# A second projection in two passes over its weights, with the third layer norm between its jobs

**Profiler page.** The page is one execution under the profiler, slowest core; times in us unless marked ns, Lnnn a source line. Parts: engine busy times, 40 slices in busy tenths (PEclk is TensorE's granted clock), DMA queues, the critical chain, the costliest instruction groups (busy, mean ns, idle before and its releaser), DMA issues.

```text
span 2789.2 us, 42901 instructions
## 1 busy us (share of the span) xinstructions
PE 2687.9 (96%) x17140; PEld 2640.5 (95%) x17140; DVE 1242.2 (45%) x2019; ACT 588.7 (21%) x1067; POOL 946.4 (34%) x687
## 2 busy tenths in 40 slices
PE   6999799999999999999998999999999999999997
PEld 6999599999999999999998999999899999999997
DVE  7556554333333333452243888711523333333335
ACT  4000443000000000141022888601210000000002
POOL 3232032333333222352222666604422222222334
PEclk9999899999999999999999999987899999999998
DMA  4334310111111111126236444343211111111111
GB/s 161 97 99 111 122 45 28 57 46 46 46 46 46 46 49 50 46 84 191 77 84 166 107 107 109 88 149 127 70 46 46 46 46 46 46 46 46 46 46 63
DMA packets 119248, 210.77 MB, mean 76 GB/s; under 512 B 33924, under 2 KB 77316, under 8 KB 118821
## 3 DMA queue, kind: packets, MB, share of 16 engines
q1 hardware_dynamic: 88644, 171.64, 20.4%
q10 hardware_dynamic: 30432, 36.62, 4.5%
HBM read 168.84 MB, written 39.39 MB: 75 GB/s over the span
## 4 chain that ended last, share of the span: by engine, by line
PE 85%; DVE 6%; DMA 3%; ACT 2%; ACTq 2%; issue 1%; POOL 1%; DVEq 0%; POOLq 0%; SPq 0%
PE bank L1361 52%; PE bank L1501 17%; PE bank L1607 5%; PE bank L1417 3%; PE bank L1591 2%; DVE xl L972 2%; ACTq L831 1%; PE bank L1675 1%; PE bank L1578 1%; PE bank L1579 1%; PE bank L1637 1%; DMA k_split<-stage_l 1%; DMA q_split<-stage_l 1%; DVE stage_l L1199 1%; POOL ssq L619 1%
## 5 line engine op out<-in xcount | busy, mean ns | idle before, releaser
L1361 PE MATMUL bank<-xh,wh 128*128 128x352 f32 x3456 | 1138.6, 329 | 46.2 <-DVE xl L972 17.3
L1361 PE MATMUL bank<-xh,wl 128*128 128x352 f32 x3456 | 1123.2, 325 | 0.0
L1361 PE MATMUL bank<-xl,wh 128*128 128x352 f32 x3456 | 1123.1, 325 | 0.0
L1361 PEld LDWEIGHTS bank<-xh,wh 128*128 128x128 f32 x3456 | 661.4, 191 | 58.4 <-issue 38.3
L607 POOL CAST wh<-w_raw 128x1024 fp32r<-128x1024 f32 x180 | 190.1, 1056 | 1521.8 <-PE bank L1361 1350.1
L1361 PEld LDWEIGHTS bank<-xl,wh 128*128 128x128 f32 x3456 | 662.7, 192 | 1.1 <-issue 0.2
L1361 PEld LDWEIGHTS bank<-xh,wl 128*128 128x128 f32 x3456 | 661.1, 191 | 0.0
L978 DVE TENSOR_TENSOR bank<-bank,rstd 128x352 f32<-128x352 f32 x312 | 150.3, 527 | 713.3 <-PE bank L1361 713.3
L609 POOL TENSOR_TENSOR wl<-w_raw,wh 128x1024 fp32r<-128x1024 f32 x180 | 449.5, 2497 | 14.4
L1501 PE MATMUL bank<-hh,wh 128*128 128x352 f32 x1056 | 342.8, 325 | 2.5 <-DVE x L1177 2.2
L1501 PE MATMUL bank<-hl,wh 128*128 128x352 f32 x1056 | 340.1, 322 | 0.0
(11 more groups left out here) (160 smaller groups left out, 2413.3 us busy)
## 6 DMA issues: line engine op xcount, KB each, us to landing
w_raw<-wstream SPq DMA_DIRECT2D x196, 512.0 KB, 3.5
k_sb<-k_split SPq DMA_DIRECT2D x16, 512.0 KB, 3.7
kp<-cache_kt SPq DMA_DIRECT2D x16, 512.0 KB, 3.5
vp<-cache_v SPq DMA_DIRECT2D x16, 512.0 KB, 5.0
cv<-x_t ACTq DMA_DIRECT2D x3, 1408.0 KB, 13.6
x<-x_t SPq DMA_DIRECT2D x3, 1408.0 KB, 10.8
k_t<-stage ACTq DMA_DIRECT2D x8, 528.0 KB, 2.9
y_t<-x ACTq DMA_DIRECT2D x24, 176.0 KB, 2.0
```

The costliest lines, as they stand in the source:

```text
L1361: mm = pe.matmul(out, a[:, slot, w], b[:, k, tgs(tg)], start=(k == 0 and i == 0), stop=(k == KC - 1 and i == 2))
```

**Timings so far.**

| | before |
|---|---|
| median of 3 runs | 2798.36 us (2793.39 to 2799.06) |
| profiled execution, its own time | 2790.98 us |
| its span | 2789.2 us, granted clock 0.97 |
| TensorE busy | 2687.9 us (96%) |
| VectorE, ScalarE, GpSimd busy | 1242.2, 588.7, 946.4 us |
| chain that ended last | TensorE 85%, VectorE 6%, DMA 3%, ScalarE 2% |

**Reference program.**

```python
def layer_norm(x, g, b):
    mu = jnp.mean(xf, axis=-1, keepdims=True)
    xc = xf - mu
    y = xc * lax.rsqrt(jnp.mean(xc * xc, axis=-1, keepdims=True) + LN_EPS)
    return y * g + b

def conformer_conv(h, buf, ...):
    a = h @ w_pw1 + b_pw1
    u = a[..., :d] * jax.nn.sigmoid(a[..., d:])
    c = depthwise_conv(concat([buf, u]), w_dw) + b_dw      # width 31, causal
    c = jax.nn.silu(layer_norm(c, ln_g, ln_b))
    return c @ w_pw2 + b_pw2, new_buf

x = x + conformer_conv(rms_norm(x, norm_mix), ...)
x = x + (jax.nn.silu(h @ w_gate) * (h @ w_up)) @ w_down    # h = rms_norm(x, norm_ffn)
```

**Patch.** The jobs of token groups 0 and 1 now come first (four output blocks for each, then the other four with two groups in turn), and those of group 2 last, one per output block. For these the weights of the projection are loaded and split a second time: the weight stream in memory has 8 more units. The third group's layer norm is placed among the jobs: its centring behind the second add, its squares on ScalarE and its sums on TensorE around jobs 8 and 9, its scaling on VectorE behind the eighth add. The high and low parts of the normed output are written in phase order, without a stride, so the projection's results are in phase order too, and the add to `x` reads and writes `x` with a stride instead.

```diff
--- before.py
+++ after.py
@@ -65,7 +65,7 @@
 
 U_PW1 = 0
 U_PW2 = U_PW1 + 16
-U_FFN0 = U_PW2 + 8
+U_FFN0 = U_PW2 + 16
 U_K = U_FFN0 + 3 * FC
 U_V = U_K + 8
 U_Q = U_V + 8
@@ -124,7 +124,11 @@
            [(u, tg) for u in range(wide, KC) for tg in range(NTG)]
 
 
-PAIR_FIRST, FOUR_FIRST = layer_jobs(2), layer_jobs(4)
+PAIR_FIRST = layer_jobs(2)
+
+PW2_JOBS = [(u, tg) for tg in range(2) for u in range(4)] + [(u, tg) for u in range(4, KC) for tg in range(2)] + \
+           [(u, 2) for u in range(KC)]
+LN_LAST = 8
 
 PAIR_LAST = [(u, tg) for u in range(KC - 2) for tg in range(NTG)] + \
             [(u, tg) for tg in range(NTG) for u in (KC - 2, KC - 1)]
@@ -765,20 +769,25 @@
                 act.activation(by_phase(xg[:, j % 3]), cvp[:, c, :, mgs(tg)], ACT.Silu, bias=pcol("ln_b", c),
                                scale=pcol("ln_g", c)).then_inc(Glu.act, 1)
                 act.wait_ge(Glu.act, j + 1)
-                act.activation(from_tokens(xh[:, c, tgs(tg)]), by_phase(xg[:, j % 3]), ACT.Copy).then_inc(Glu.hi, 1)
-
-        for tg in range(NTG):
+                act.activation(xh[:, c, tgs(tg)], xg[:, j % 3], ACT.Copy).then_inc(Glu.hi, 1)
+
+        for tg in range(2):
             ln_squares(tg)
             ln_tail(tg)
 
 
-        for j, (u, tg) in enumerate(FOUR_FIRST):
+        for j, (u, tg) in enumerate(PW2_JOBS):
+            if j == LN_LAST:
+                act.wait_ge(n_ffn0.ssq, 2 + LN_LAST)
+                ln_squares(2)
+                ln_tail(2)
+                act.wait_ge(Glu.sqr, 2 + NTG * KC)
             act.wait_ge(l_pw2.out, l_pw2.base + j + 7)
             square(n_ffn0, j, x[:, u, tgs(tg)])
             if u == KC - 1:
                 for c in range(KC):
                     split_hi(n_ffn0, "g_ffn0", c, tg)
-        inverse_roots(n_ffn0, lambda tg: DN[tg % 2])
+        inverse_roots(n_ffn0, lambda tg: (DN[1], DN[0], DN[1])[tg])
 
 
         def ffn(f, n_next, g_next):
@@ -1085,36 +1094,36 @@
                      .then_inc(Glu.y, 1)
                 if c:
                     v.wait_ge(Glu.hi, j)
-                    v.tensor_tensor(from_tokens(xl[:, c - 1, tgs(tg)]), by_phase(xg[:, (j - 1) % 3]),
-                                    from_tokens(xh[:, c - 1, tgs(tg)].bitcast(F32)), ALU.subtract)\
-                     .then_inc(Glu.ready, 1)
+                    v.tensor_tensor(xl[:, c - 1, tgs(tg)], xg[:, (j - 1) % 3],
+                                    xh[:, c - 1, tgs(tg)].bitcast(F32), ALU.subtract).then_inc(Glu.ready, 1)
 
         ln_centre(0)
         ln_centre(1)
         ln_scale(0)
-        ln_centre(2)
         ln_scale(1)
 
 
         def add_pw2(j):
-            u, tg = FOUR_FIRST[j]
+            u, tg = PW2_JOBS[j]
             v.wait_ge(l_pw2.done, l_pw2.base + j + 1)
             v.wait_ge(x_in[tg], 32)
-            v.scalar_tensor_tensor(out=x[:, u, tgs(tg)], in0=PW2_BANKS[j % 5][:, 0:TG], scalar=pcol("b_pw2", u),
-                                   in1=x[:, u, tgs(tg)], op0=ALU.add, op1=ALU.add).then_inc(l_pw2.out, 1)
+            rows = from_tokens(x[:, u, tgs(tg)])
+            v.scalar_tensor_tensor(out=rows, in0=by_phase(PW2_BANKS[j % 5][:, 0:TG]), scalar=pcol("b_pw2", u),
+                                   in1=rows, op0=ALU.add, op1=ALU.add).then_inc(l_pw2.out, 1)
 
         clear_ssq(n_ffn0)
-        for j in range(4):
+        added = 0
+        for j, (u, tg) in enumerate(PW2_JOBS):
             add_pw2(j)
-        ln_scale(2)
-        for j in range(4, KC * NTG):
-            u, tg = FOUR_FIRST[j]
-            add_pw2(j)
-            if u < KC - 1:
-                add_square(n_ffn0, FOUR_FIRST[j - 4][1], j - 4)
-            else:
-                for jj in range(j - 4 if tg == 0 else j, j + 1):
-                    add_square(n_ffn0, FOUR_FIRST[jj][1], jj)
+            until = j + 1 if j < LN_LAST or u == KC - 1 else max(LN_LAST, j - 3)
+            for jj in range(added, max(added, until)):
+                add_square(n_ffn0, PW2_JOBS[jj][1], jj)
+            added = max(added, until)
+            if j == 1:
+                ln_centre(2)
+            elif j == LN_LAST - 1:
+                ln_scale(2)
+            if u == KC - 1:
                 for c in range(KC):
                     split_lo(n_ffn0, "g_ffn0", c, tg)
 
@@ -1447,28 +1456,30 @@
 
 
         ln_square_sums(0)
-        for j, (u, tg) in enumerate(FOUR_FIRST):
-            if tg == 0:
-                unit_ready(U_PW2 + u)
+        for j, (u, tg) in enumerate(PW2_JOBS):
+            unit = U_PW2 + u + (KC if tg == 2 else 0)
+            if tg != 1:
+                unit_ready(unit)
             pe.wait_ge(l_pw2.out, l_pw2.base + j + 2)
             if j == 3:
                 pe.wait_ge(Glu.cen, 2 * KC)
-            release = j == 0 or FOUR_FIRST[j - 1] == (u - 1, NTG - 1)
-            ready = (Glu.ready, tg * KC) if j == FOUR_FIRST.index((0, tg)) else None
-            project((U_PW2 + u) % RING, tg, PW2_BANKS[j % 5], l_pw2.done, release, ready)
-            if j == 0:
+            release = j == 0 or tg == 2 or PW2_JOBS[j - 1] == (u - 1, 1)
+            ready = (Glu.ready, tg * KC) if j == PW2_JOBS.index((0, tg)) else None
+            project(unit % RING, tg, PW2_BANKS[j % 5], l_pw2.done, release, ready)
+            if j == 1:
                 ln_square_sums(1)
-            elif j == 4:
+            elif j == LN_LAST + 1:
                 ln_square_sums(2)
-        mean_square(n_ffn0, 0, DN[0], (KC - 1) * NTG + 1)
+            elif j == 2 * KC + 3:
+                mean_square(n_ffn0, 0, DN[1], 2 * KC - 1)
         pe.wait_ge(l_pw2.out, l_pw2.base + 6 + KC * NTG)
 
         def late_ffn0(jj):
             if jj == 0:
-                mean_square(n_ffn0, 1, DN[1], (KC - 1) * NTG + 2)
+                mean_square(n_ffn0, 1, DN[0], 2 * KC)
             elif jj == 1:
                 pe.wait_ge(n_ffn0.ln, 1)
-                mean_square(n_ffn0, 2, DN[0], KC * NTG)
+                mean_square(n_ffn0, 2, DN[1], KC * NTG)
 
         def late_ffn1(jj):
             if jj == 1:
@@ -1752,7 +1763,7 @@
     pw1 = _units(conv_w_pw1[0])
     pw1 = np.stack([pw1[:KC], pw1[KC:]], axis=1).reshape(2 * KC, P, KC * P)
     wstream = np.concatenate([
-        pw1, _units(conv_w_pw2[0]), _ffn_units(ffn_w_gate[0], ffn_w_up[0], ffn_w_down[0]), _units(w_kv),
+        pw1, _units(conv_w_pw2[0]), _units(conv_w_pw2[0]), _ffn_units(ffn_w_gate[0], ffn_w_up[0], ffn_w_down[0]), _units(w_kv),
         _units(w_q[0]), _units(w_o[0]), _units(w_o[0]), _ffn_units(ffn_w_gate[1], ffn_w_up[1], ffn_w_down[1])])
     params = np.concatenate([
         _cols(norm_mix[0]), _cols(norm_ffn[0]), _cols(kv_norm), _cols(norm_mix[1]), _cols(norm_ffn[1]),
```

**Estimate beforehand.** TensorE was taken as the limit wherever it has operands; costs of 4 + 1 + 1 us less 2 us, so 4 us, against 6.3 us won gave 2796 us, 2.4 us less, range 2788 to 2802.

**After the run.** Change in run time: +0.37%.

The change made the kernel slower: 2801.99 us (median of 20 runs, 2794.75 to 2809.51) against 2791.91 us for the kernel before in as many runs; the ratio is 1.0037, 95% interval 1.0026 to 1.0049, so about 10 us more where 2.4 us less were forecast.

The account below looks back on a forecast made before the run.

Parts of the forecast that it names:

- the eight extra units cost TensorE nothing: In the projection's second weight stream: loading and splitting eight more weight units adds no time on TensorE.
- The rest of the sum: Over the changed stretch: new waits of 4 + 1 + 1 us, less 2 us of small waits, against 6.3 us won.
- The seam: Between projection and FFN: only the last add, under 1 us, remains of 5.5 us waiting and 1.7 us after; 6.3 us won.
- The first norm: Before the projection: phase order shortens the norm's 17 us tail by about 3 us, which the second norm gives back.
- Job 13's bank: At the third norm's scaling: a 14 us tail against three jobs, 11.4 us; TensorE waits some 4 us, perhaps 1 us more.
- Smaller waits from the adds' chain and the third sums: In the projection: strided adds chained with their squares hold job 5 and the third sums about 1 us more.
- The small waits of the second and third norm: In the projection: both norms are already hidden but for about a microsecond each; 2 us of small waits go.
- The named way to the other side: In the single-job stretch: VectorE's add, square and sum fall behind, late adds hold banks; some 8 us more, 2804 us.

**Why the prediction was wrong.**

The forecast was 2.4 us less; measured were about 10 us more, a ratio of 1.0037 (1.0026 to 1.0049) against the kernel before. The main cause is GpSimd. The second weight stream makes it split eight more units, about 3.6 us each (1.06 us for the cast and 2.50 for the subtraction in the kernel before), in the stretch where VectorE has most to do, and VectorE's operations that read two SBUF tiles are held while GpSimd's splits read SBUF: one of 0.53 us, begun 0.2 us behind a subtraction of GpSimd, took 2.70 us. With all but 8 of 1024 columns of those eight splits left out, and nothing else changed, the kernel went from a ratio of 1.0037 to 0.9997 (0.9988 to 1.0007), about 11 us; with constant fills of about the same length in their place it stayed at 1.0003 (0.9990 to 1.0015).

The step that failed is the sentence that the eight extra units cost TensorE nothing, a term put at nothing without a reason. In the trace TensorE indeed never waits for a weight unit. What it leaves out is VectorE: its low splits (the operations that make the low part of the FFN's normed input) take 0.578 us each without GpSimd's extra splits and up to 2.73 us with them, sixteen of them 20.6 us instead of 9.2. TensorE then waits for the adds to `x` that stand behind them and give back its PSUM banks: 13.6 us in all, and 4.9 us without the extra splits. The kernel before showed a sign of it in its own low splits (one tile's view: duration in ns, least, median, longest):

```profile
L972 DVE SCALAR_TENSOR_TENSOR xl<-x,par,xh x24: 568/580/2714, 430.2 to 447.8; 128x352 fp32r<-128x352 f32 x24
```

The rest of the sum came out near enough as a whole: without the extra splits' work, 0.9997 (0.9988 to 1.0007) is in keeping with the 2.4 us forecast (0.9991). Part of that is luck, since single terms were off both ways, as the points below show.

The Trainium skill has this as a rule, in SBUF — State Buffer, section Who interferes with whom: a VectorE instruction with two SBUF inputs contends with a GpSimd instruction that reads SBUF, not with one that only writes it; the contention is an exclusive lock, and issue order decides who blocks. The runs agree: a low split took 576 to 583 ns with the fills and up to 2.73 us with the subtractions; and the add, with one input in PSUM and one in SBUF, keeps to 834 to 976 ns beside the same subtractions.

Point by point (jobs are one output block for one token group, counted from 0 like the adds behind them; the seam is where the projection ends and the FFN begins):

- The seam. Forecast: the wait of 5.5 us before the FFN and 1.7 us of lower clock behind it go, for one add of under 1 us. The wait became 0.94 us and the two jobs went from 9.29 to 7.95 us, so 5.9 us won (5.46 - 0.94 + 1.34) against 6.3 forecast. Right.
- The first norm. Forecast: 3 us shorter, and given back by the second norm. The copies took 0.50 us and the subtractions 0.53 where nothing held them (0.70 on average), near the 0.55 estimated. The gain was kept: phase order alone made the kernel before 0.14% faster (0.05 to 0.24%), about 4 us, and with token order put back into the changed kernel its ratio was 1.0064 (1.0045 to 1.0082) instead of 1.0037. Too pessimistic.
- Job 13's bank. Forecast: VectorE enters the third norm's scaling before add 8, which must empty the bank that job 13 needs; TensorE waits 4 us, then perhaps 1 us of lower clock. The wait was 6.0 us and the clock cost 1.9. Without GpSimd's extra splits the wait was 1.75 us. The mechanism was right; most of what was measured came from the stretched operations.
- Smaller waits from the adds' chain and the third sums, forecast at 1 us: 1.0 + 1.2 + 3.1 us, and 1.4 us of lower clock in the sums. With GpSimd's extra splits left out, five adds put before and inside the scaling, and the sums one job later, the waits of 3.1 and 1.75 us went and the kernel reached 0.9985 (0.9975 to 0.9994). By the ratios that is some 3 us more, though the interval overlaps that of 0.9997.
- The small waits of the second and third norm, of which 2 us were to go. They were only 0.5 us each in the kernel before, and the second norm's became 1.0 us. Nothing went.
- The named way to the other side: VectorE's chain of add, square and sum falls behind in the single-job stretch, late adds hold banks, 2804 us. Late adds did hold banks, but behind the stretched low splits and the third scaling; without GpSimd's extra splits no job but job 13 waited more than 1.2 us for an add. That 2804 lies close to the measured 2802 is luck too: it was set on 2798.36 us for the kernel before, which over 20 runs took 2791.91, so this way was priced at 0.2% and 0.37% was measured.

The account of the stretch from the projection's first matmul to the second pair of FFN jobs, 12.8 us longer in the two traces, closes: waits of TensorE behind job 0's first matmul went from 10.2 us (4.7 in the norms, 5.5 at the seam) to 20.3 (3.6 in the norms, 13.6 for adds, 3.1 at the sums), 10.1 more; the lower clock cost 1.9 us behind each of the two large waits and no longer 1.3 us behind the seam, 2.5 more. That is 12.6 us. Two more items nearly cancel: the 16 matmuls of the third norm's sums took 7.29 us behind their wait, at a granted clock of 0.77, against 5.86 at 1.00 in the kernel before (1.4 more), and jobs 0 to 4 with the second norm's sums took 31.6 us besides their waits, against 32.6 (1.1 less).

Reordering did not repair it. With the low splits spread two by two the kernel stayed at a ratio of 1.0036, with four adds put before and inside the third scaling it took 1.0021 (1.0012 to 1.0031), with both 1.0022: then the wait stood at the seam, where it was 8.2 us. What did repair it was to do without a second stream. The last four output blocks lie in the four ring slots together, so they can be done group by group from one stream; that gave the seam's gain by itself (a ratio of 0.9975, 0.9963 to 0.9987), and with phase order the fastest kernel measured, 2777.66 us, 0.9961 (0.9948 to 0.9974).

**What to carry to other kernels.**

Work put on an engine that has time to spare is not free if another engine's operations overlap it: before a GpSimd pass is doubled, look in the trace for operations of one shape whose longest time is several times the shortest, and see what GpSimd read at that moment. A group's order can often be changed within the weights that already lie in the ring; try that before loading and preparing them twice. And a block of work that stands before an operation that frees a bank is paid in the wait for that bank. Here such operations put between the block's steps took the wait of 6.0 us away, but part of it came back at later jobs, and the gain by the ratios was not clear of noise.

**What was not expected of the hardware.**

Beside GpSimd's subtractions of 2.5 us, which read two SBUF tiles, VectorE's operations with two SBUF inputs took up to 2.73 us instead of 0.58; three fills of 0.956 us each per unit, which read none, did not stretch them measurably (576 to 583 ns).

TensorE's lower clock is part of the price of a long wait. After the 6.0 us without work the granted clock was at its lower level (windows of the kernel after: busy us of each engine, granted clock as a share of full, DMA share, GB/s):

```profile
401.00:403.00 2.00, 1.53 (x5) 1.53 (x6) 2.00 (x4) 0.99 (x2) 0.00 (x0) 0.50 0.00 0
401.00:411.00 10.00, 9.53 (x50) 9.53 (x51) 5.63 (x8) 1.99 (x4) 3.46 (x2) 0.81 0.00 0
```

0.50 is 1.2 of 2.4 GHz. The waits of 6.0 and 4.4 us cost 1.9 us each beyond their length and the one of 3.1 us cost 1.4; the one of 0.94 us at the seam cost 0.3 us, and the removal of the longer wait there brought 1.3 us. A fifth of the loss in the stretch does not appear among the waits at all.
